# Two segments of a hybrid encoder share their projection weights, and two more convolve on VectorE

**Trace summary.** One profiled execution on the slowest core, in us unless ns is written; L12 is line 12 of the kernel. 1 busy time (PEld: TensorE's weight loads), 2 busy tenths in 40 slices (PEclk: granted clock), 3 DMA queues, 4 the chain that ended last, 5 costly groups with the idle time before them and its releaser, 6 DMA issues.

```text
span 2888.7 us, 48197 instructions; the slowest of 8 cores (2872.9 to 2888.7 us)
## 1 busy us (share of the span) xinstructions
PE 2801.5 (97%) x14770; PEld 1334.6 (46%) x14770; DVE 1849.1 (64%) x4174; ACT 1245.3 (43%) x2012; POOL 591.1 (20%) x1058
## 2 busy tenths in 40 slices
PE   6799999999999999999999999999999999999997
PEld 2444444444444444444444444444444444444443
DVE  2646564676666776767666776667766676667436
ACT  4444535363523645245452554425444254533111
POOL 4343314211111121211211121111111111111000
PEclk9999999999999999999999999999999999999999
DMA  9869898976666765755757566666666566566642
GB/s 205 111 87 155 122 138 131 142 120 95 97 97 103 111 95 88 107 92 98 108 84 113 89 100 100 97 107 97 92 104 98 100 95 105 89 103 107 113 73 73
DMA packets 283505, 306.28 MB, mean 106 GB/s; under 512 B 12120, under 2 KB 274936, under 8 KB 283256
## 3 DMA queue, kind: packets, MB, share of 16 engines
q0 software_dynamic: 272512, 269.04, 63.3%
q1 hardware_dynamic: 10496, 34.09, 4.2%
q10 hardware_dynamic: 248, 0.08, 0.0%
HBM read 563.56 MB, written 8.65 MB: 198 GB/s over the span
## 4 chain that ended last, share of the span: by engine, by line
PE 89%; DMA 5%; DVE 2%; issue 2%; ACT 1%; POOL 0%; another core or an unknown queue 0%; DVEq 0%; ACTq 0%; POOLq 0%; SPq 0%
PE PS L999 29%; PE PS L1009 29%; PE PS L895 14%; PE PS L982 7%; PE PS L937 3%; DMA MR<-w_in 3%; PE PS L991 2%; DMA FR<-w_ff 1%; PE PS L879 1%; DMA GW<-w_in 1%; PE PS L925 1%; PE PS L918 0%; PE PS L965 0%; PE PS L955 0%; PE PS L956 0%
## 5 line engine op out<-in xcount | busy, mean ns | idle before, releaser
L999 PE MATMUL PS<-XB,FR 128*128 128x512 bf16 x4096 | 919.0, 379 | 2.2 <-DMA FR<-w_ff 2.1
L1009 PE MATMUL PS<-FR,H 128*128 128x512 bf16 x4032 | 909.4, 380 | 6.7 <-DVE H L1377 2.8
L999 PEld LDWEIGHTS PS<-XB,FR 128*128 128x128 bf16 x4096 | 396.6, 98 | 464.8 <-issue 6.8
L1009 PEld LDWEIGHTS PS<-FR,H 128*128 128x128 bf16 x4032 | 389.4, 98 | 459.9 <-issue 15.3
L1149 ACT ACTIVATE H<-PS 128x512 bf16<-128x512 f32 x512 | 294.5, 595 | 465.4 <-PE PS L999 465.1
L895 PE MATMUL PS<-XB,MR 128*128 128x512 bf16 x1984 | 465.2, 383 | 10.6 <-DMA MR<-w_in 10.2
L1377 DVE TENSOR_TENSOR H<-H 128x512 bf16<-128x512 bf16 x388 | 165.0, 426 | 382.3 <-ACT H L1149 376.4
L1390 DVE TENSOR_TENSOR XF<-XF,PS 128x512 f32<-128x512 f32 x384 | 256.2, 684 | 139.9 <-PE PS L1009 139.0
L895 PEld LDWEIGHTS PS<-XB,MR 128*128 128x128 bf16 x1984 | 187.6, 98 | 225.2 <-issue 22.7
L1037 ACT ACTIVATE XH<-XF 128x1024 bf16<-128x1024 f32 x112 | 118.5, 1058 | 340.4 <-DVE XF L1371 339.7
L676 POOL DMA_DIRECT2D FR<-w_ff x143 | 129.2, 904 | 597.5 <-PE PS L999 293.2
(11 more groups left out here) (145 smaller groups left out, 2808.8 us busy)
## 6 DMA issues: line engine op xcount, KB each, us to landing
FR<-w_ff POOLq DMA_DIRECT2D x143, 1024.0 KB, 10.5
MR<-w_in POOLq DMA_DIRECT2D x77, 1024.0 KB, 10.2
MR<-w_out POOLq DMA_DIRECT2D x32, 1024.0 KB, 10.8
XF<-x SPq DMA_DIRECT2D x16, 512.0 KB, 16.1
LNG<-ln_g SPq DMA_DIRECT2D x16, 512.0 KB, 6.4
LNB<-ln_b SPq DMA_DIRECT2D x16, 512.0 KB, 8.1
y<-XF SPq DMA_DIRECT2D x16, 512.0 KB, 3.1
FR<-w_in POOLq DMA_DIRECT2D x3, 1024.0 KB, 50.7
```

Of the source, the lines that this page charges most:

```text
L999: ins = e.matmul(ps[:, :], lhsT=W[:, k, (j % 4) * 128:(j % 4 + 1) * 128], rhs=XB[:, k, tok], start=k == 0, stop=k == 7)
L1009: ins = e.matmul(ps[:, :], lhsT=H[:, j, p:p + 128], rhs=W[:, j, :], start=j == 0, stop=j == 7)
```

**Old kernel.**

| what | before |
|---|---|
| time, median of 3 | 2890.18 us (2887.84 to 2892.83) |
| profiled execution, its own time | 2890.5 us |
| span of its slowest core (7) | 2888.7 us |
| TensorE (PE) busy | 2801.5 us, 97% |
| VectorE (DVE) busy | 1849.1 us, 64% |
| ScalarE (ACT) busy | 1245.3 us, 43% |
| GpSimd (POOL) busy | 591.1 us, 20% |
| chain that ended last | PE 89%, DMA 5%, DVE 2%, issue 2%, ACT 1% |
| 1 MB weight load, issue to landing | 10.2 us (`MR<-w_in`), 10.8 us (`MR<-w_out`), 10.5 us (`FR<-w_ff`) |
| tap convolution on VectorE, later layers (L1267) | 144 operations, mean 750 ns |

**Computes.**

```python
def causal_conv(x, w):                     # 4 taps
    xp = jnp.pad(x, ((0, 0), (CONV_WIDTH - 1, 0), (0, 0)))
    y = w[0] * xp[:, 0:S]
    for j in range(1, CONV_WIDTH):
        y = y + w[j] * xp[:, j:j + S]
    return y

def hybrid_mixer(x, w_in, b_gate, w_conv, hn_g, w_pool, pool_scale, w_out):
    u = x @ w_in                           # columns q, k, v, gates, o, p
    qk = jax.nn.silu(causal_conv(u[..., OFF_Q:OFF_V], w_conv))
    ...
    h = mlstm_chunkwise(q, k, v, i_pre, f_pre)
    y_m = sigmoid(u[..., OFF_O:OFF_P]) * head_norm(h) * hn_g
    y_p = multiscale_pool(u[..., OFF_P:D_IN], w_pool, pool_scale)
    return jnp.concatenate([y_m, y_p], axis=-1) @ w_out

for l in range(DEPTH):                     # DEPTH 4, SEQ 2048, D_MODEL 1024
    x = layer_norm(ALPHA * x + hybrid_mixer(x, ...), ln1_g[l], ln1_b[l])
    x = layer_norm(ALPHA * x + jnp.square(relu(x @ w1[l])) @ w2[l], ln2_g[l], ln2_b[l])
```

**Patch.** The q and k tiles of segment 0 serve segment 1 as well (26 tiles in place of 28 in layer 0). Segment 1's projections and convolutions move into segment 0's attention chunks, its gate, output-gate and gate-scan steps to segment 0's output projection. The diagonals of segments 0 and 1 are made once and kept in the first half of `H`; segment 1's q and k are kept in the second half. Segments 2 and 3 of layer 0 convolve on VectorE, as the later layers do. At the start GpSimd issues the gate weights first, and makes the constants ahead of all but the first of the mixer's tiles; VectorE no longer waits for the constants before its first casts.

```diff
-DVE_FROM = 1
+DVE_FROM = 2
-M_AT = (15.0, 20.0, 32.0, 38.0, 26.0)
+M_AT = (17.5, 25.0, 39.0, 46.0, 32.0)
 def mixer_stream(l, s):
+    def conv(t, s=s):
+        if l * 4 + s < DVE_FROM:
+            add(("conv", t), s=s)
         else:
-            add(("dconv", t), ("silu", t))
+            add(("dconv", t), ("silu", t), s=s)
+    first, second = (l, s) == (0, 0), (l, s) == (0, 1)
+    if not second:
+        add(("gate", 0), ("o", 0), ("o", 1), ("o", 2), ("o", 3), ("proj", 0), ("proj", 1), ("gt0", 0))
+        for t in range(8):
+            if 0 < t < 7:
+                add(("proj", t + 1))
+            conv(t)
...
+            if first and t % 2 == 1:
+                add(("pool", t // 2))
+                if t > 1:
+                    add(("pmap", t // 2 - 1))
     add(("ktr", 0), ("v", 0), ("s", 0))
-    if not first:
-        add(("pool", 0))
+    add(("pmap", 3) if first else ("pool", 0))
     for c in range(4):
...
         add(("hn", c))
-        if not first:
+        if first:
+            for t in (2 * c, 2 * c + 1):
+                add(("proj", t), s=1)
+                if t:
+                    conv(t - 1, s=1)
+        else:
             add(("pmap", c))
-    add(("outp", 0), ("outp", 1), ("outp", 2), ("ht", 3))
-    add(*(("outp", c) for c in range(3, 8)))
+    if first:
+        conv(7, s=1)
+        add(("gate", 0), s=1)
+    add(("outp", 0), ("outp", 1), ("outp", 2), ("ht", 3), ("outp", 3))
+    if first:
+        add(("gt0", 0), s=1)
+    add(("outp", 4))
+    for c in (5, 6, 7):
+        if first:
+            add(("gt%d" % (c - 4), 0), s=1)
+        add(("outp", c))
+    if first:
+        add(("o", 0), ("o", 1), ("o", 2), ("o", 3), s=1)
...
+def m_order():
+    out = []
+    for g in range(4 * NSEG):
+        out += [(g, n) for n in ("o", "q", "k", "v", "p", "wo0", "wo1") if not (g == 1 and n in ("q", "k"))]
+    return out
...
+def m_last(x):
+    if x.kind == "proj":
+        return x.i in (3, 7) and (x.l, x.s) != (0, 0)
+    return (x.kind in TILE and x.i == 3) or (x.kind == "outp" and x.i in (3, 7))
 def m_slot(i):
     if i < 5:
-        return (("m", 0), ("m", 1), ("f", 0), ("f", 2), ("f", 1))[i]
+        return (("m", 0), ("m", 1), ("f", 2), ("f", 1), ("f", 0))[i]
...
+        def qk(l, s):
+            if (l, s) == (0, 1):
+                return H[:, 0:4, SEG:2 * SEG], H[:, 4:8, SEG:2 * SEG]
+            return QT[:, :, :], KT[:, :, :]
+        def dg_of(g, t):
+            return H[:, t, 0:SEG].rearrange("p (a c) -> p a c", c=128) if g < 2 else DG[t % 2]
...
+            fill_gw(0)
             fill_m(0)
-            fill_gw(0)
-            fill_m(1)
-            fill_wp(0)
-            for nm in (4, 2, 3):
-                fill_m(nm)
-            nm = 5
...
             q.wait_ge(consts_made, 22)
+            fill_m(1)
+            fill_wp(0)
+            for nm in (4, 2, 3):
+                fill_m(nm)
+            nm = 5
...
+                if kind == "gate" and g == 0:
+                    q.wait_ge(params_made, 3)
+                    for t in range(4):
+                        make_dg(0, t)
...
-                    if l < DVE_FROM:
-                        for j in range(4):
-                            c = l * 32 + j * 8 + t
-                            ins = e.tensor_scalar(out=DG[t % 2][:, j, :], in0=IDENTB[:, :], scalar1=WCVT[:, c:c + 1], scalar2=None, op0=ALU.mult)
-                        ins.then_inc(pool_dg, 1)
+                    if g == 0 and t < 4:
+                        make_dg(0, t + 4)
...
                     else:
-                        q.wait_ge(params_made, 1)
+                        done(q, "conv", 0, 1, 7)
+                    if p:
+                        done(q, "oo", 0, 1, 3)
                     h = H[:, j, p:p + 512]
...
-            q.wait_ge(consts_made, 22)
-            for kind, l, s, i, b, banks, sq in steps:
+            for st in steps:
+                kind, l, s, i, b, banks, sq = st
...
                     if g == 0:
+                        q.wait_ge(consts_made, 22)
                         q.wait_ge(params_made, 1)
```

More of the change, by code:

```diff
@@ L56, in mixer_stream, with add @@
     w = []
-    def add(*kinds):
+    def add(*kinds, s=s):
         for kind, i in kinds:
             w.append(Want(kind, l, s, i, -1))
[L62 to L66, removed]
-        if l < DVE_FROM:
-            add(("conv", t))
-        else:
-            add(("dconv", t), ("silu", t))
[L71 to L76, removed]
+    def conv(t, s=s):
+        if l * 4 + s < DVE_FROM:
+            add(("conv", t), s=s)
+        else:
+            add(("dconv", t), ("silu", t), s=s)
[6 more added lines that the diff above has]
+            conv(t)
+            if t in GT_AT:
+                add(("gt%d" % (GT_AT.index(t) + 1), 0))
+            if first and t % 2 == 1:
+                add(("pool", t // 2))
+                if t > 1:
+                    add(("pmap", t // 2 - 1))
     add(("ktr", 0), ("v", 0), ("s", 0))
-    if not first:
-        add(("pool", 0))
+    add(("pmap", 3) if first else ("pool", 0))
     for c in range(4):
@@ L143, in parts @@
     if k == "gate":
-        return [("ACT", 0.67, ["PE"], 1), ("SP", 8.5, ["ACT"], 0)]
+        return [("ACT", 0.67, ["PE"], 1), ("SP", 8.5, ["ACT"], 0)] + ([("POOL", 9.8, [], 0)] if (l, s) == (0, 0) else [])
     if k == "o":
@@ L158, in parts @@
         return [("ACT", 0.7, ["PE"], 1)]
-    if k == "proj" and l >= DVE_FROM:
+    if k == "proj" and l * 4 + s >= DVE_FROM:
         last = [("dconv", l, s, i - 2, "DVE")] if i >= 2 else []
@@ L166, in parts @@
     if k == "proj":
-        return [("POOL", 2.9, [("conv", l, s, i - 2, "PE")] if i >= 2 else [], 0),
+        return [("POOL", 2.9 if l * 4 + s > 1 or ((l, s) == (0, 0) and i < 4) else 0.4, [("conv", l, s, i - 2, "PE")] if i >= 2 else [], 0),
                 ("ACT", 0.6, ["PE"] + ([("conv", l, s, i - 2, "PE")] if i >= 2 else []), 1), ("POOL", 0.25, ["ACT"], 0)]
@@ L218, in needs @@
     if k == "conv":
-        return [("proj", l, s, i, "ACT"), ("proj", l, s, i, "DG")]
+        dg = {0: ("gate", 0, 0, 0, "POOL") if i < 4 else ("proj", 0, 0, i - 4, "POOL"), 1: ("proj", 0, 0, 3, "POOL")}
+        return [("proj", l, s, i, "ACT"), dg.get(l * 4 + s, ("proj", l, s, i, "DG"))]
     if k in ("ktr", "s"):
-        return [("conv" if l < DVE_FROM else "silu", l, s, 7, "ACT")]
+        return [("conv" if l * 4 + s < DVE_FROM else "silu", l, s, 7, "ACT")]
     if k == "oo":
@@ L238, in needs, with m_tile @@
     return []
-M_LAST = (("o", 3), ("proj", 3), ("proj", 7), ("pool", 3), ("v", 3), ("outp", 3), ("outp", 7))
-M_FIRST = {("o", 0): 0, ("proj", 0): 1, ("proj", 4): 2, ("v", 0): 3, ("pool", 0): 4, ("outp", 0): 5, ("outp", 4): 6}
+TILE = {"o": "o", "v": "v", "pool": "p"}
+def m_order():
[3 more added lines that the diff above has]
+    return out
+M_AT_OF = {t: i for i, t in enumerate(m_order())}
+def m_tile(x):
+    if x.kind == "proj":
+        name = "q" if x.i < 4 else "k"
+    elif x.kind == "outp":
+        name = "wo%d" % (x.i // 4)
+    else:
+        name = TILE.get(x.kind)
+    g = x.l * NSEG + x.s
+    if name is None:
+        return None
+    return M_AT_OF[(0 if g == 1 and name in ("q", "k") else g, name)]
+def m_last(x):
+    if x.kind == "proj":
+        return x.i in (3, 7) and (x.l, x.s) != (0, 0)
+    return (x.kind in TILE and x.i == 3) or (x.kind == "outp" and x.i in (3, 7))
 def x_at(x):
@@ L262, in m_next @@
 def m_next(x):
-    return "f" if (x.l, x.s) == (0, 0) and (x.kind, x.i) in (("proj", 7), ("v", 3), ("pool", 3)) else "m"
+    return "f" if m_tile(x) in (2, 3, 4) else "m"
 def f_last(x, segs):
@@ L330, in start_of @@
             t = max([t] + [bank_free[bk] + SEM for bk in banks_of(n, x)])
-            if (x.kind, x.i) in M_FIRST:
-                wi = (x.l * 4 + x.s) * 7 + M_FIRST[(x.kind, x.i)]
+            wi = m_tile(x)
+            if wi is not None:
                 if wi >= len(landed["m"]):
@@ L338, in start_of @@
                 if wi == len(blks) * 16 - 1:
-                    wi, ring = len(order) * 7, "m"
+                    wi, ring = len(M_AT_OF), "m"
                 if wi >= len(landed[ring]):
@@ L390, in schedule @@
             end[key + ("PE",)] = free["PE"]
-            if (x.kind, x.i) in M_LAST:
+            if m_last(x):
                 free["DMA"] = max(free["DMA"], free["PE"]) + DMA_US
@@ L616, in build, with dg_made @@
         dve_ffn = sem("dve_ffn")
-        MI = {"o": 0, "q": 1, "k": 2, "v": 3, "p": 4, "wo0": 5, "wo1": 6}
+        M_TILES = 7 * L * NSEG - 2
         MCOL = {"q": 0, "k": 512, "v": 1024, "o": 1544, "p": 2056}
+        def qk(l, s):
[4 more added lines that the diff above has]
+            return H[:, t, 0:SEG].rearrange("p (a c) -> p a c", c=128) if g < 2 else DG[t % 2]
+        def dg_made(g, t):
+            return (t + 1, 8)[g] if g < 2 else (g - 1) * 8 + t + 1
         def gate_v(l, s, k):
@@ L641, in uq_read @@
             pl, ps_ = (l, s) if i >= 2 else prior(l, s)
-            if pl < DVE_FROM:
```

(79 more changed lines are left out.)

2 lines of the change are left out of this document (1 added, 1 removed).

**Forecast.** TensorE was taken to bound the kernel, busy for 2801.5 of 2888.7 us. The sum was 2890.2 - 13.9 (convolutions moved off) - 10 (gaps filled) = 2866 us, 8 times in 10 between 2850 and 2881.

**Effect.** Change in run time: +0.7%.

The changed kernel took 2912.28 us (median of 5) against 2890.43 us before: a ratio of 1.007, 95% interval 1.0057 to 1.0082. The profiled execution took 2908.27 us, 18.5 us more in span than the one before.

The account below looks back on a forecast made before the run.

Parts of the forecast that it names:

- 16 x 0.87 = 13.9 us come off the end: Layer 0, third and fourth segment: sixteen tap convolutions of 0.87 us each leave TensorE, and all 13.9 us shorten the time.
- MLP blocks stand ready to cover the longer chain as in the later layers: Where layer 0's third and fourth segments run, ready MLP blocks cover the longer DVE chain, so all 13.9 us are gained.
- DVE's 36 us of work: Third and fourth segment of layer 0: the moved convolutions become 48 DVE operations of about 0.75 us, some 36 us.
- TensorE idle 1.3 of 40 us: Where the third and fourth segments run, TensorE leaves 1.3 of 40 us idle while DVE is busy for 31.
- half of 20.4 us of gaps, 10 us: First two segments: TensorE idles 20.4 us in three 20 us windows; filling them and saving two weight loads gains 10 us.
- The rival that I gave: Query and key tiles held longer leave one ring slot; three exposed loads cost 31 us, 2907 us; slower over 0.2%: 0.05.

**Why the prediction was wrong.**

The kernel was forecast 24 us faster (2866 us) and came out 21.9 us slower (2912.28 against 2890.43 us, ratio 1.007).

The main cause is the convolution of the third and fourth segment on DVE. Alone, in the kernel before, it makes the time 1.0083 (1.0056 to 1.0109): it takes 64 matmuls, 13.8 us at full speed, off TensorE, and TensorE idles 112.1 us in place of 86.5 on the mean of the eight cores. The rest of the change, the sharing of tiles between the first two segments with its order and start, costs as well, 1.005 (1.0032 to 1.0068) alone. The two do not add up: both together make 1.007, and the changed kernel with these convolutions back on TensorE took 2905.81 us, only 6.5 us less. How the 21.9 us divide therefore depends on which part is taken away first. What is shown is that each part alone lengthens the time where a gain was forecast, and the DVE part more (by 0.8 against 0.5%, with intervals that overlap).

The step "16 x 0.87 = 13.9 us come off the end" was right about the work: 64 matmuls are gone. It failed in the sentence that carried it, that MLP blocks stand ready to cover the longer chain as in the later layers. From 360 to 640 us, where these segments run, TensorE idles 16 us more on the mean of the eight cores (360 to 440, 440 to 500 and 580 to 640 us together), more than the whole gain. With the convolutions back on TensorE the last two of these stages lose 1.8 and 1.1 us in place of 4.3 and 7.7; the first still loses 9.8, so that gap comes with the sharing too. On DVE the eight blocks of a segment take 35 and 41 us from the first tap to the last, against 29 us from the first convolution to the last on TensorE (core 7, timeline); the prediction counted DVE's 36 us of work, but not how long a block takes to come back through ScalarE, DVE and ScalarE again. The merged list fills that time with MLP steps of the two segments that are ready; they are then missing behind the fourth segment's output projection. There the list has 20 us until the next MLP block in place of 33, the norm is not done, and 136 MLP matmuls run from 580 to 640 us where 226 did. That the cover was used up too early is read from these traces, not tested by itself. Keeping the old order was no way out: with it the late gap shrank to 1.6 us on core 7, but 14.1 and 12.8 us of idle stood inside the two convolution stages (3.3 and 0.2 before), and the ratio was 1.0064. I had read "TensorE idle 1.3 of 40 us" (320 to 360 us) as cover at hand; it showed that TensorE had nothing to wait for with the short chain. In the later layers DVE convolves too, and there TensorE is idle for 3.4 us of 1500 (1000 to 2500 us, before); an MLP block there always has two segments. That contrast is observed, not tested.

What in the longer way holds the mixer back is settled only in part. It is not DVE's arithmetic alone: with the taps of the third and fourth segment cut to 8 of 512 columns the changed kernel took 1.0054 of the time before in its own order, where the eight blocks still needed 34 and 37 us, and 1.0052 in a list merged for the shorter time. The gap after the output projection stayed in both, but the next layer's mixer steps, with full taps, stand in the chain that leads to it, so for that gap DVE's time was not tested. In the old order short taps took two fifths of the idle time out of the convolution stages (14.2 to 8.6 and 14.1 to 8.4 us, mean of the eight cores). ScalarE's second pass over each projection (0.68 us), its in-order SiLU and table loads, and the steps that the merging rule adds are what is left; they were not separated.

The step "half of 20.4 us of gaps, 10 us" was right where it looked and wrong in the sum. On the mean of the eight cores idle fell by 7.8 us from 60 to 130 us. But 6.2 us came back from 130 to 200 us, behind the first segment's output projection, and 5.0 us in the first 60 us, where TensorE ran dry at 50 us and on core 7 waited 11.2 us for the key tile. I had named the first of these and sized it too small, and had put the second at nothing. So the first 200 us lose 3.4 us in place of gaining 10. The changed kernel with these loads issued ahead of the constants, as before, still took 1.0063 of the time.

The rival that I gave, tiles held so long that three loads are exposed, gave 2907 us, near the measured time by luck, and is not the mechanism: up to 300 us the waits for the mixer's own ring are 2.2 us after, 6.3 before. Weight loads do have a share later, but in the MLP's ring: on core 7 the gap between 360 and 440 us holds a wait of 5.6 us for an MLP tile, and with the sharing alone such waits come to 4.8 to 8.0 us on every core. Why these tiles are late was not tested.

The granted clock shows the second price of a gap. At 610 us, after an idle wait of 4.3 us, 16 matmuls took 5.7 us from the first start to the next instruction; at 0.216 us each they take 3.5. The clock granted from 610 to 613 us is 0.50 of full speed, the lower of its two levels (1.2 GHz); from 616 us it is 1.00 again (core 7 after, columns as in the tables of stages):

```profile
610.00:613.00 3.00, 2.99 (x8) 1.07 (x9) 2.48 (x10) 1.39 (x2) 0.00 (x0) 0.50 0.00 0
...
616.00:620.00 4.00, 4.00 (x26) 1.97 (x23) 3.39 (x7) 2.86 (x5) 1.59 (x2) 1.00 0.68 93
```

By the Trainium skill, "TensorE: Matmul & The Clock Gate", part 1, a clock gate passes half of the pulses after idle time; the trace agrees, with 0.50 granted behind the wait.

**What to carry to other kernels.**

A busy engine with a free neighbour is a reason to ask how long the way through the neighbour is, not only how long its operations are: here 13.8 us of matmuls became a longer chain, and TensorE's idle time grew by more than the matmuls were worth (25.6 us with this part alone). Cover for a longer chain has to be counted as a stock, in us of ready work up to the next point that the chain must reach; steps that fill one gap are gone at the next. Where a list is merged by a model, run each part of a change alone and also take each part out of the whole: two parts that look independent need not add up (here 1.005 and 1.0083 alone, 1.007 together).

**What was not expected of the hardware.**

A DVE tap operation on 8 columns took 224 ns, on 512 columns 750 ns: 64 times fewer columns are only 3.3 times shorter, so short taps take 0.7 us, not nothing, from each block's chain. The row of the short taps, 250 to 520 us (busy us, mean ns):

```profile
L1350 DVE SCALAR_TENSOR_TENSOR CA<-UQ,WCVT,CA 128x8 f32<-128x8 bf16 x24 | 5.4, 224 | 2.1 <-issue 0.3
```

A table load of ScalarE, ahead of a gate step for which TensorE waits 4.7 us inside the convolution stage, takes 1.28 us of its own, and the activation that needs it starts right behind, 1.30 us after the load began (the kernel before with DVE taps in its old order):

```profile
291.61 1.28 ACT L1081 ACT_TABLE_LOAD   x1 [0.40 <-DVE TR L1230]
...
292.91 0.22 ACT L1081 ACTIVATE SCR<-TR 1x16 f32<-1x16 f32 x1
```

By the Trainium skill, "ScalarE: Activation LUTs", "What ACT_TABLE_LOAD costs", a load takes 1283 ns and a drain of about 1380 ns comes on top. The trace agrees on the load; the drain is not seen here, and the measurement decides.
